# Gate spread of an expert layer: one fp32 product of 128 columns against rounded-format products of 256, and 120 early experts in place of 63

### What is the reference?

```
gate[t, i, j] = sum of the gates of token t's choices (i, j)
a[t, i, j]    = gelu(h[t] . u[i, j])
y[t]          = sum over i, j of gate[t, i, j] * a[t, i, j] * v[i, j]
```

### What was edited?

The spread's operands are kept in the rounded format. VectorE compares both key rows of a group in one instruction of 1024 elements (`compared`), and multiplies the first keys' one-hot rows by the high and the low part of the gates in a second one of 1024 (`weighed_pair`); these two gate parts are made once for each half of the tokens (`split_gates`). TensorE multiplies, for each token, the second keys' one-hot rows by both, side by side: 256 columns, into two banks for a group. VectorE adds the two halves out of PSUM (`summed`, 1024 elements into 512) into an SBUF tile in the constant area `rows`. ScalarE's copy and VectorE's multiplication read that tile. The one-hot tiles and the sum tile are single, where the old one-hot tiles and banks were double and triple. `CHUNKS` goes from 4 to 11 and `E_FIRST` from 31 to 32, so 120 experts are early and 8 late. The GELU of an early expert's covered part is done in place in its bank.

```diff
-E_FIRST, CHUNKS, GROUPS = 31, 4, T // 4
+E_FIRST, CHUNKS, GROUPS = 32, 11, T // 4
+DOWN_BANKS = 3
...
 def early_cut(k):
-    return 0 if k < E_FIRST else min(early_group(k) + 3, GROUPS)
+    return 0 if k < E_FIRST else min(((k - E_FIRST) * KD + KD - 1 + CHUNKS // 2 - 1) // CHUNKS + 1, GROUPS)
...
+        hots = parts("hots", NK * T, 4)[:, :, :].rearrange("p (f b) (t k) -> p f (b t) k", f=2, k=NK)
+        pair_hot = parts("pair_hot", NK * T + 4 * T, 4)[:, :, :].rearrange("p t (m k) -> p t m k", k=NK)
...
+        def spread_bank(g):
+            return bank[:, 2 * (g % 2):2 * (g % 2) + 2, :].rearrange("p b (t m k) -> p (b t) m k", m=2, k=NK)
+        spread_sum = rows[:, 0:512].rearrange("p (t k) -> p t k", k=NK)
...
             def spread(g):
-                u = g % 2
-                pe.wait_ge(s["one_hot_1"], 4 * g + 4)
-                pe.wait_ge(s["one_hot_2"], g + 1)
-                if g >= 3:
-                    pe.wait_ge(s["spread_weighed"], g - 2)
+                pe.wait_ge(s["pair_weighed"], g + 1)
+                if g >= 2:
+                    pe.wait_ge(s["spread_summed"], g - 1)
                 for i in range(4):
-                    mm = pe.matmul(bank[:, g % 3, i * P:(i + 1) * P], one_hots(2 + u)[:, i, :], one_hots(u)[:, i, :],
-                                   start=True, stop=True)
+                    mm = pe.matmul(spread_bank(g)[:, i, :, :], hots[:, 1, i, :], pair_hot[:, i, :, :], start=True, stop=True)
                 mm.then_inc(s["spread"], 1)
...
-                    if k - 3 >= E_FIRST:
-                        act.wait_ge(s["early_weighed"], k - 3 - E_FIRST + 1)
-                    ins = nc.scalar.activation(b[:, T:T + c], b[:, 0:c], ACT.Gelu)
+                    ins = nc.scalar.activation(b[:, 0:c], b[:, 0:c], ACT.Gelu)
...
-                act.wait_ge(s["spread"], g + 1)
-                nc.scalar.copy(gates[:, first:NK, 4 * g:4 * g + 4],
-                               bank[:, g % 3, :].rearrange("p (t i) -> p i t", t=4)[:, first:NK, :])\
+                act.wait_ge(s["spread_summed"], g + 1)
+                nc.scalar.copy(gates[:, first:NK, 4 * g:4 * g + 4], spread_sum.rearrange("p t k -> p k t")[:, first:NK, :])\
...
-            turned_out("chosen", chosen_t, 3)
+            iota_p = bank[:, 7, 0:NK]
+            gate_parts = bank[:, 7, NK:NK + 2 * P].rearrange("p (m t) -> p m t", m=2)
+            dve.wait_ge(s["copied_act"], COPY["mem_v"][0] + 4)
+            link(v.tensor_copy(iota_p, const("iota")))
+            def split_gates(t):
+                whole = chosen_t[:, 2, t * P:(t + 1) * P]
+                link(v.tensor_copy(gate_parts[:, 0, :].bitcast(F32R), whole))
+                link(v.tensor_tensor(gate_parts[:, 1, :].bitcast(F32R), whole, gate_parts[:, 0, :], ALU.subtract))
+            dve.wait_ge(s["turned"], TURN["chosen"][0] + 2)
+            v.tensor_copy(chosen_t[:, 2, :], bank[:, 1, 0:T]).then_inc(s["turned_out_dve"], 1)
+            dve.wait_ge(s["turned_out_dve"], TURN["chosen"][2] + 1)
+            split_gates(0)
             dve.wait_ge(s["turned_out_act"], TURN["chosen"][1] + 1)
...
             def compared(g):
-                u = g % 2
-                keys4 = chosen_t[:, 1, 4 * g:4 * g + 4].unsqueeze(2).broadcast_to([P, 4, NK])
-                v.tensor_tensor(one_hots(2 + u), iota4, keys4, ALU.is_equal).then_inc(s["one_hot_2"], 1)
-                for i in range(4):
-                    of = lambda f: chosen_t[:, f, 4 * g + i:4 * g + i + 1]
-                    v.tensor_scalar(one_hots(u)[:, i, :], iota_p, of(0), of(2), ALU.is_equal, ALU.mult)\
-                        .then_inc(s["one_hot_1"], 1)
+                if g:
+                    dve.wait_ge(s["spread"], g)
+                link(v.tensor_tensor(hots, iota8, chosen_t[:, 0:2, 4 * g:4 * g + 4].unsqueeze(3).broadcast_to([P, 2, 4, NK]), ALU.is_equal))
+            def weighed_pair(g):
+                if g == GROUPS // 2:
+                    split_gates(1)
+                at = 4 * g % P
+                v.tensor_tensor(pair_hot, hots[:, 0, :, :].bitcast(F32).unsqueeze(2).broadcast_to([P, 4, 2, NK]),
+                                gate_parts[:, :, at:at + 4].rearrange("p m t -> p t m").unsqueeze(3).broadcast_to([P, 4, 2, NK]), ALU.mult)\
+                    .then_inc(s["pair_weighed"], 1)
+            def summed(g):
+                if g:
+                    dve.wait_ge(s["spread_weighed"], g)
+                dve.wait_ge(s["spread"], g + 1)
+                v.tensor_reduce(spread_sum, spread_bank(g).rearrange("p t m k -> p t k m"), AX, ALU.add).then_inc(s["spread_summed"], 1)
...
             compared(0)
-            compared(1)
+            weighed_pair(0)
             for g in range(GROUPS):
                 n = early_ready(g)
                 of_group = gates[:, 0:n, 4 * g:4 * g + 4]
-                if g + 2 < GROUPS:
-                    dve.wait_ge(s["spread"], g + 1)
-                    compared(g + 2)
+                if g + 1 < GROUPS:
+                    compared(g + 1)
+                summed(g)
+                if g + 1 < GROUPS:
+                    weighed_pair(g + 1)
+                dve.wait_ge(s["spread_summed"], g + 1)
                 dve.wait_ge(s["spread_copied"], g + 1)
                 dve.wait_ge(s["gelu_done"], n)
-                v.tensor_tensor(of_group, bank[:, g % 3, :].rearrange("p (t i) -> p i t", t=4)[:, 0:n, :], of_group, ALU.mult)\
+                v.tensor_tensor(of_group, spread_sum.rearrange("p t k -> p k t")[:, 0:n, :], of_group, ALU.mult)\
                     .then_inc(s["spread_weighed"], 1)
```

More of the change, by code:

```diff
@@ L409, in two_blocks @@
             "head_mean", "head_root", "gate_shifted", "gate_exp",
-            "one_hot_1", "one_hot_2", "spread", "spread_copied",
+            "pair_weighed", "spread", "spread_summed", "spread_copied",
             "gelu_done", "weighed", "late_joined", "spread_weighed", "early_weighed",
@@ L962, in early_down @@
                 if c0 == 0:
-                    if k >= 3:
-                        pe.wait_ge(s["gelu_done"], k - 2)
-                    if k - 3 >= E_FIRST:
-                        pe.wait_ge(s["early_weighed"], k - 2 - E_FIRST)
+                    if k >= DOWN_BANKS:
+                        pe.wait_ge(s["gelu_done"], k - DOWN_BANKS + 1)
+                    if k - DOWN_BANKS >= E_FIRST:
+                        pe.wait_ge(s["early_weighed"], k - DOWN_BANKS + 1 - E_FIRST)
                     if c1 == KD:
-                        channels_slot(n, bank[:, 4 + k % 3, 0:T], h_t)
+                        channels_slot(n, bank[:, 4 + k % DOWN_BANKS, 0:T], h_t)
                         return
@@ L971, in early_down @@
                 for c in range(c0, c1):
-                    mm = product(bank[:, 4 + k % 3, 0:T], both(w_parts, every, n % NS, slice(c * P, (c + 1) * P)),
+                    mm = product(bank[:, 4 + k % DOWN_BANKS, 0:T], both(w_parts, every, n % NS, slice(c * P, (c + 1) * P)),
                                  both(h_t, every, c, slice(0, T)), start=(c == 0), stop=(c == KD - 1))
@@ L985, in _ @@
             early_down(E_FIRST - 1, 0, KD)
-            one_hots = lambda b: work[:, b * 512:(b + 1) * 512].rearrange("p (t k) -> p t k", t=4)
             def spread(g):
-                u = g % 2
-                pe.wait_ge(s["one_hot_1"], 4 * g + 4)
-                pe.wait_ge(s["one_hot_2"], g + 1)
-                if g >= 3:
-                    pe.wait_ge(s["spread_weighed"], g - 2)
+                pe.wait_ge(s["pair_weighed"], g + 1)
+                if g >= 2:
+                    pe.wait_ge(s["spread_summed"], g - 1)
                 for i in range(4):
-                    mm = pe.matmul(bank[:, g % 3, i * P:(i + 1) * P], one_hots(2 + u)[:, i, :], one_hots(u)[:, i, :],
-                                   start=True, stop=True)
+                    mm = pe.matmul(spread_bank(g)[:, i, :, :], hots[:, 1, i, :], pair_hot[:, i, :, :], start=True, stop=True)
                 mm.then_inc(s["spread"], 1)
@@ L1847, in gelu_early @@
                 act.wait_ge(s["spent"], STEP["early_down"] + k + 1)
-                c, b = 4 * early_cut(k), bank[:, 4 + k % 3, :]
+                c, b = 4 * early_cut(k), bank[:, 4 + k % DOWN_BANKS, :]
                 if c:
-                    if k - 3 >= E_FIRST:
-                        act.wait_ge(s["early_weighed"], k - 3 - E_FIRST + 1)
-                    ins = nc.scalar.activation(b[:, T:T + c], b[:, 0:c], ACT.Gelu)
+                    ins = nc.scalar.activation(b[:, 0:c], b[:, 0:c], ACT.Gelu)
                 if c < T:
@@ L2700, in _ @@
+            dve.wait_ge(s["turned"], TURN["chosen"][0] + 2)
+            v.tensor_copy(chosen_t[:, 2, :], bank[:, 1, 0:T]).then_inc(s["turned_out_dve"], 1)
+            dve.wait_ge(s["turned_out_dve"], TURN["chosen"][2] + 1)
+            split_gates(0)
             dve.wait_ge(s["turned_out_act"], TURN["chosen"][1] + 1)
-            dve.wait_ge(s["turned_out_dve"], TURN["chosen"][2] + 1)
```

(7 more changed lines are left out.)

### What does the profiler show before the change?

How to read it: one execution, slowest core, us unless ns; L and a number is a source line. 1 busy time by engine, 2 the same in 40 slices (tenths; PEclk the granted TensorE clock), 3 DMA queues, 4 the chain that set the end, 5 groups by cost and what they waited for, 6 DMA issues and landing times.

```text
span 1468.5 us, 26006 instructions
## 1 busy us (share of the span) xinstructions
PE 1452.9 (99%) x8740; PEld 1290.4 (88%) x8740; DVE 876.3 (60%) x2193; ACT 780.0 (53%) x1321; POOL 1015.0 (69%) x807
## 2 busy tenths in 40 slices
PE   8999999999999999999999999999999999999997
PEld 6789999999999888888888888888899889888886
DVE  4663399949998655553333333335678634387776
ACT  6576545454444554544444444447665766544454
POOL 6749898975555000039999999998954476599986
PEclk9999999999999999999999999999999999999999
DMA  7536667653334555566666666666643444466664
GB/s 259 158 95 191 181 189 236 193 167 113 111 116 122 192 191 198 187 194 191 189 192 189 191 190 190 190 191 179 196 143 94 154 149 143 135 189 191 189 190 129
DMA packets 137574, 252.87 MB, mean 172 GB/s; under 512 B 16464, under 2 KB 18896, under 8 KB 136848
## 3 DMA queue, kind: packets, MB, share of 16 engines
q1 hardware_dynamic: 135392, 243.79, 54.8%
q10 hardware_dynamic: 1872, 6.41, 1.3%
q0 software_dynamic: 224, 1.54, 0.3%
HBM read 248.54 MB, written 3.15 MB: 171 GB/s over the span
## 4 chain that ended last, share of the span: by engine, by line
PE 93%; DVE 2%; POOL 2%; ACT 1%; issue 1%; DMA 1%; SPq 0%; ACTq 0%; POOLq 0%; DVEq 0%
PE bank L547 10%; PE bank L548 10%; PE bank L549 10%; PE bank L1024 8%; PE bank L565 6%; PE bank L570 6%; PE bank L566 5%; PE bank L561 5%; PE bank L1512 5%; PE bank L556 5%; PE bank L557 5%; PE bank L1027 4%; PE bank L996 4%; PE bank L1515 3%; POOL w_both L514 2%
## 5 line engine op out<-in xcount | busy, mean ns | idle before, releaser
L514 POOL TENSOR_TENSOR w_both<-ring,w_both 128x512 fp32r<-128x512 f32 x784 | 997.5, 1300 | 438.0 <-ACT w_both L1575 429.0
L1575 ACT CAST w_both<-ring 128x1024 fp32r<-128x1024 f32 x452 | 474.4, 1050 | 489.6 <-PE bank L549 204.9
L547 PE MATMUL bank<-w_both,act_hi 128*128 128x512 f32 x512 | 200.2, 391 | 0.4 <-DVE act_lo L2748 0.4
L548 PE MATMUL bank<-w_both,act_hi 128*128 128x512 f32 x512 | 200.0, 391 | 0.0
L549 PE MATMUL bank<-w_both,act_lo 128*128 128x512 f32 x512 | 199.2, 389 | 0.0
L2769 DVE TENSOR_REDUCE work<-bank 128x256 f32<-128x512 f32 x64 | 44.3, 692 | 164.2 <-PE bank L1027 164.2
L556 PE MATMUL bank<-h_both,w_both 128*128 128x256 f32 x568 | 141.5, 287 | 0.0
L557 PE MATMUL bank<-h_both,w_both 128*128 128x256 f32 x568 | 139.2, 283 | 0.0
L1024 PE MATMUL bank<-h_both,w_both 128*128 128x512 f32 x512 | 126.4, 389 | 0.0
L2743 DVE TENSOR_TENSOR w_both<-ring,w_both 128x1024 fp32r<-128x1024 f32 x63 | 77.2, 1225 | 69.3 <-ACT w_both L1575 68.0
L549 PEld LDWEIGHTS bank<-w_both,act_lo 128*128 128x128 f32 x512 | 96.1, 188 | 20.6
(11 more groups left out here) (477 smaller groups left out, 2824.8 us busy)
## 6 DMA issues: line engine op xcount, KB each, us to landing
ring<-weights_in SPq DMA_DIRECT2D x910, 256.0 KB, 3.0
mem_kv<-arena ACTq DMA_DIRECT2D x2, 1024.0 KB, 7.0
arena<-mem_kv ACTq DMA_DIRECT2D x2, 1024.0 KB, 8.8
ring<-weights_in SPq DMA_DIRECT2D x8, 200.0 KB, 2.5
ring<-weights_in SPq DMA_DIRECT2D x8, 144.0 KB, 2.5
xres<-x_in SPq DMA_DIRECT2D x2, 512.0 KB, 5.4
arena<-mem_in POOLq DMA_DIRECT2D x1, 1024.0 KB, 6.6
arena<-rows_in ACTq DMA_DIRECT2D x2, 512.0 KB, 4.4
```

Source lines behind the costliest of these rows:

```text
L514: nc.gpsimd.tensor_tensor(w_lo[:, k, at], ring[:, k, at], w_hi[:, k, at].bitcast(F32), ALU.subtract).then_inc(s[done], 1)
L547: pe.matmul(out_, a[0], b[0], start=start, stop=False, **kw)
L548: pe.matmul(out_, a[0], b[1], start=False, stop=False, **kw)
L1575: nc.scalar.copy(w_hi[:, k, :], ring[:, k, :]).then_inc(s["hi_made"], 1)
```

### How fast was the old version?

| | |
|---|---|
| median of three runs | 1470.25 us (1470.01 to 1471.08) |
| profiled execution: span from the first to the last instruction | 1468.5 us |
| what lies around the span, against the median | 1.75 us |
| TensorE, VectorE, ScalarE, GpSimd busy | 99%, 60%, 53%, 69% of the span |
| mean granted TensorE clock | 0.999 of 2.4 GHz |
| spread of the gates (first spread to the bridge) | 320.70 to 469.69 us |
| `early_up` | 472.6 to 644.6 us |
| late stage | 644.6 to about 1000 us |

### What did the forecast say?

TensorE bounds the old kernel; in the new spread the VectorE–TensorE circle sets the pace. 294.4 + 14.9 + 0.6 + 0.7 + 2.9 − 149.0 − 158.6 = +5.9 us, so 1476.1 us; range 1457 to 1488.

### Did it help?

New time over old: 1.0072, so slower.

The changed kernel takes 1481.18 us (median of four runs, 1480.37 to 1481.75) against 1470.33 for the one before on the same chip: ratio 1.0072, interval 1.0058 to 1.0087, that is 10.85 us slower. Its profiled execution has a span of 1478.5 us, 10.0 more than before, at a mean granted clock of 0.999.

The account below looks back on a forecast made before the run.

Parts of the forecast that it names:

- collisions: In the spread, VectorE's multiplication with two SBUF inputs waits for GpSimd in 3 of 8 groups: 24 × 0.62 = 14.9 us.
- circle: Spread's closed loop of VectorE's comparison, sum and weighing, then TensorE's products: 4.6 us a group, 64 × 4.60 = 294.4 us.
- 57 experts moved: Experts moved from late stage to early: each saves 2.78 us, 158.6 us together; one extra before the choice costs 2.88.
- TensorE's share: TensorE's work in a new group: 37 × 0.12 = 4.44 us; setting the pace, it would make the stage 284.2 us.
- the two bounds: Time of a spread product with a rounded one-hot: 0.12 us like other rounded products, or 0.20 like the fp32 ones.
- The tile read as dear as PSUM: Readers of the SBUF sum tile: multiplication 0.46 us mean, copy about 0.34, with 0.15 fixed cost either way.
- Rival 3: Multiplication out of SBUF cheaper by up to half its fixed 0.15 in each of 64: −4.8 us, 1471.3; chance 0.13.
- Rival 1: No collisions, multiplication ahead of GpSimd in all groups: 1461.2 us, or 1451 with the circle at 4.44; chance 0.29.
- The signs it named: Spread starts 4.6 us apart, above 5 in three of eight; longest multiplication near 1.5; wrong if TensorE waits on weight slots.

Follow-up runs that it names:

- turned tile: Changed kernel with its SBUF sum tile laid out by key first, token second, so copy and multiplication read neighbours without a step; 1467.14 us.
- Without GpSimd's reads: Changed kernel with GpSimd writing zeros for most low weight parts of the stage instead of subtracting, that part left out of the result; 1466.19 us.
- With the casts in another order: Changed kernel with ScalarE casting the next weights ahead of its copy of the gates in 5 groups of 8; 1469.97 us.
- With the cast first: Kernel whose GpSimd writes zeros without reading, with ScalarE's cast of the next weights also put ahead of its copy; 1459.3 us.

### Why was the prediction right, and where its size was off?

The direction held: +5.9 us were forecast and +10.85 measured. The mechanism held for the collisions, but they alone don't make the change slower. The turned tile has them all and no step, and that kernel is 3.2 us faster than the one before (1467.14 against 1470.29). What makes the change slower are the stepped reads, which the forecast had put at nothing; with its circle alone put right it would have come to 5.9 − 9.6 = −3.7 us. It named the right direction because its circle was too long by nearly as much as the step costs, and that was luck. By its steps:

- **57 experts moved** (158.6 us, and 2.9 for the one before the choice): right. 5.51 and 2.73 us stand as before; the first spread comes 3.0 later, forecast 0.6 + 2.9.
- **TensorE's share, 4.44:** right. The kernel with the sum in PSUM comes down to 4.43 to 4.46 in its first groups after the first (4.50), so a product with a rounded one-hot costs 0.12, the lower of the two bounds.
- **The circle, 4.60:** too long by 0.15, worth 64 × 0.15 = 9.6 us. It measures 4.45. A result that VectorE waits for from itself starts the next instruction 0.04 later, not 0.08 (358.10 + 1.21 to 359.35), and TensorE starts about 0.05 after the weighing, not 0.25: 365.28 + 1.21 = 366.49, and the products start at 366.54. The 0.25 had been read at the stage's first spread, and was no row of the steady state. The forecast therefore had TensorE wait in nearly every group; it waits in 23.
- **Collisions, 24 × 0.62 = 14.9:** right in number, place and price. 23 are prolonged, 22 of them in the groups that follow one in which two experts end, as forecast (the 23rd is group 31, which the second split delays). Each waits 20.2 / 23 = 0.88 us, forecast 0.9, and by themselves they cost 13.5 us of stage. Without GpSimd's reads there are none. The rule of the Trainium skill, "SBUF — State Buffer" (Who interferes with whom), is borne out: with the sum in PSUM, one SBUF input, none is long, and a long one lasts until the half that was running at its start is over.
- **The tile read as dear as PSUM:** this is the term that failed, put at nothing and worth 12.5 us. The multiplication was carried over with its old 0.46 mean, and the copy with its 0.34 out of PSUM. Out of the stepped SBUF tile they take 0.69 without any collision and 0.59. The later GELU that follows was forecast to be in time. The Trainium skill has a rule that had been passed over, "SBUF — State Buffer" (Door 1: The DMA port swizzle): successive accesses to the same 16 bytes of SBUF, four fp32 values, get the full rate, and each access that goes on to other 16 bytes pays a penalty. The traces agree in kind: a step of 512 bytes costs 1.9 ns an element, none 1.1, and turning the tile brings the copy from 593 to 372 ns. Only these two layouts were run, so where the penalty begins isn't shown.
- **Rival 3, a multiplication cheaper out of SBUF:** wrong. Read without a step it takes 0.284 at 128 elements, out of PSUM 0.284. The errata rule of the Trainium skill ("VectorE: DVE Perf Modes", The TRN2 errata) does not show in VectorE's rows.
- **Rival 1, a stage of TensorE's pace:** it was right on the circle and named 1451 for the case that nothing collides. The version with the sum in PSUM, 1453.07, is that case.
- **The signs it named:** late experts, up products and the three instructions of 1.2 us came as forecast, and 22 of the 63 distances between spreads are above 5 us. But the others are 4.45 to 4.99 and not 4.6, and the multiplication's longest is 1.88 against a median of 0.87, forecast 1.5 against 0.45. One sign of being wrong occurred as well: TensorE waits 3.2 us for weight slots, in nine places.

Two errors of opposite sign, −9.6 for the circle and +12.5 for the step, left some +5 us with smaller ones. Which multiplications are long is settled by the traces: those that start while a half of GpSimd's subtraction runs. With the casts in another order they are others. What stays open is how the 12.5 us of the step divide between the multiplication (14.8 us more) and the copy (16.2 us more, which makes GELU later): no run parts the two readers.

### What carries over to other kernels?

Where a sum or partial result is moved from PSUM into SBUF, price each of its readers again: whether it now has a second SBUF input while GpSimd reads SBUF, and with what step it reads; here each cost about 13 us, and leaving the sum in PSUM undid both. A latency for a circle is read in the steady state, between two instructions that already follow each other closely, and not at a stage's start. When one engine is full, set up its account for the stage, instruction by instruction with its waits: a wait that one experiment removes may come back as another.

### What did the runs show of the hardware that was not expected?

- Reading fp32 with a step of 512 bytes costs VectorE 1.9 ns an element out of SBUF and 1.1 out of PSUM. ScalarE's copy, with the same step, takes 593 ns in the mean out of SBUF and 338 out of PSUM; without the step 372 out of SBUF, 32 to 38 more than out of PSUM at every size. Writing the sum with a step of 16 bytes, in the turned tile, cost VectorE nothing (1226 ns against 1224).
- Each side waits for the other. In the changed kernel the 46 halves of GpSimd's subtraction that begin while a multiplication runs take 1.29 to 1.92 us, with a median of 1.55; the others take 1.27 to 1.32. With the sum in PSUM, where 24 halves begin in that way, the longest of all 175 took 1.33.
- GpSimd's writes into SBUF, without reads, neither wait nor make wait. With the cast first, nine multiplications start while such a write runs, and none is longer for it; and in the kernel without that order 50 writes begin while a multiplication runs and take 0.53 us like the rest.
- With TensorE idle 1.1 to 2.9 us of each 4.45 its granted clock fell to a mean of 0.78; with 16.5 us of idle over 317 it stayed at 1.00.
